# Expert weights in row pairs per partition, and rows turned with a column step of two

### What is the reference?

```python
gate = jnp.sum(jax.nn.one_hot(expert_id, N_EXPERTS, dtype=f32) * (p_grp * top_w)[..., None], axis=1)
hid = jax.nn.silu(jnp.einsum("td,edf->tef", t, w_eg)) * jnp.einsum("td,edf->tef", t, w_eu)
y = jnp.einsum("tef,efd->td", hid * gate[..., None].astype(hid.dtype), w_ed)
```

### What was edited?

A unit of gate and up weights now holds 256 neighbouring feature rows, two in each partition, in place of two blocks of 128 rows: a partition's part of one matrix is then one run of 2 KB in memory where it was two runs of 1 KB. The two transfers of a down unit each take 64 whole rows of 4 KB, where each took 128 half rows of 2 KB. As a partition now holds features 2p and 2p+1, each transpose takes every second column of a stretch of 256. In the weight tile the two gate rows come first and then the two up rows, so a matmul's 512 moving columns are two runs of 256 with 256 columns between them.

```diff
-        w_eg_u = a["w_exp_gate"].rearrange("l e (k p) f -> p (l e k) f", p=P)
-        w_eu_u = a["w_exp_up"].rearrange("l e (k p) f -> p (l e k) f", p=P)
+        w_eg_u = a["w_exp_gate"].rearrange("l e (j p i) f -> p (l e j) (i f)", p=P, i=2)
+        w_eu_u = a["w_exp_up"].rearrange("l e (j p i) f -> p (l e j) (i f)", p=P, i=2)
...
                         if q < 4:
-                            c = (l * NE + e) * KC + 2 * q
-                            dst = dst.rearrange("p (k i f) -> p k i f", k=2, i=2)
-                            sp.dma_start(dst[:, :, 0, :], w_eg_u[:, ds(c, 2), :]).then_inc(s_rawx[j % EXU], 16)
-                            sp.dma_start(dst[:, :, 1, :], w_eu_u[:, ds(c, 2), :]).then_inc(s_rawx[j % EXU], 16)
+                            c = (l * NE + e) * (KC // 2) + q
+                            for i, w_ in enumerate((w_eg_u, w_eu_u)):
+                                sp.dma_start(dst[:, 512 * i:512 * i + 512].rearrange("p (o n) -> p o n", o=1), w_[:, ds(c, 1), :]).then_inc(s_rawx[j % EXU], 16)
                         else:
                             c = (l * NE + e) * 2 + q - 4
 
-                            sp.dma_start(dst[:, 0:512], w_ed_u[ds(c * P, P), 0:512]).then_inc(s_rawx[j % EXU], 16)
-                            sp.dma_start(dst[:, 512:], w_ed_u[ds(c * P, P), 512:D]).then_inc(s_rawx[j % EXU], 16)
+                            for i in range(2):
+                                sp.dma_start(dst[i * HD:(i + 1) * HD, :], w_ed_u[ds(c * P + i * HD, HD), :]).then_inc(s_rawx[j % EXU], 16)
...
                         for k in range(KC):
-                            ins = tr(psf[:, k * P:(k + 1) * P], xg[:, e % 2, k * P:(k + 1) * P], ident)
+                            ins = tr(psf[:, k * P:(k + 1) * P], xg[:, e % 2, 2 * P * (k // 2) + k % 2:2 * P * (k // 2 + 1):2], ident)
...
                                 for q, (w, h) in enumerate(ws):
-                                    ins = mm(ps[:, 4 + e % 2, :], (xT_hi, xT_lo)[h][:, e % 2, k, :], w[:, 512 * kk:512 * kk + 512],
+                                    ins = mm(ps[:, 4 + e % 2, :].rearrange("p (i f) -> p i f", i=2), (xT_hi, xT_lo)[h][:, e % 2, k, :],
+                                             w.rearrange("p (i k f) -> p i k f", i=2, k=2)[:, :, kk, :],
                                              start=(k == 0 and q == 0), stop=(k == KC - 1 and q == 2))
```

### What did one profiled run look like?

One profiled execution on the slowest core, in us unless ns is written; L12 is line 12 of the kernel. 1 busy time (PEld: TensorE's weight loads), 2 busy tenths in 40 slices (PEclk: granted clock), 3 DMA queues, 4 the chain that ended last, 5 costly groups with the idle time before them and its releaser, 6 DMA issues. The chain is left out here.

```text
span 2015.7 us, 31581 instructions
## 1 busy us (share of the span) xinstructions
PE 1774.4 (88%) x11735; PEld 1546.7 (77%) x11735; DVE 1112.0 (55%) x1607; ACT 699.8 (35%) x1022; POOL 614.9 (31%) x414
## 2 busy tenths in 40 slices
PE   4899999999999995799659999999989999759990
PEld 0799999888898973667449999998879898647770
DVE  2357775555222255788673777655522322678885
ACT  2133332445000002677633333135420000237773
POOL 2443434322354440000114334333224445110001
PEclk8899999999999997899879999999999999869995
DMA  7322221212355566999772222231225556189985
GB/s 279 93 70 67 57 74 50 68 56 67 112 168 170 163 238 230 338 376 375 256 239 67 61 66 59 61 78 51 72 67 178 152 176 221 74 267 376 375 294 187
DMA packets 301809, 323.94 MB, mean 161 GB/s; under 512 B 46392, under 2 KB 244296, under 8 KB 301680
## 3 DMA queue, kind: packets, MB, share of 16 engines
q1 hardware_dynamic: 272992, 242.26, 38.3%
q10 hardware_dynamic: 21200, 52.65, 7.0%
q0 software_dynamic: 7488, 27.27, 3.6%
HBM read 288.22 MB, written 33.90 MB: 160 GB/s over the span
## 5 line engine op out<-in xcount | busy, mean ns | idle before, releaser
L797 POOL CAST w_hi<-raw 128x1024 fp32r<-128x1024 f32 (+1 forms) x173 | 171.6, 992 | 836.4 <-PE ps L1828 506.9
L1828 PE MATMUL ps<-hT_hi,w_hi 128*128 128x320 f32 x1728 | 401.9, 314 | 9.9 <-issue 4.0
L1828 PE MATMUL ps<-hT_hi,w_lo 128*128 128x320 f32 x1728 | 395.6, 310 | 0.0
L1828 PE MATMUL ps<-hT_lo,w_hi 128*128 128x320 f32 x1728 | 395.4, 310 | 0.0
L799 POOL TENSOR_TENSOR w_lo<-raw,w_hi 128x1024 fp32r<-128x1024 f32 (+1 forms) x173 | 375.2, 2169 | 25.6 <-issue 1.1
L1828 PEld LDWEIGHTS ps<-hT_hi,w_hi 128*128 128x128 f32 x1728 | 288.8, 189 | 18.7 <-issue 11.3
L1828 PEld LDWEIGHTS ps<-hT_lo,w_hi 128*128 128x128 f32 x1728 | 291.2, 189 | 0.0
L1828 PEld LDWEIGHTS ps<-hT_hi,w_lo 128*128 128x128 f32 x1728 | 290.7, 189 | 0.0
L830 POOL DMA_INDIRECT xg<-h_scratch,sidx x32 | 31.2, 975 | 398.8 <-PE ps L2271 281.5
L1127 ACT ACTIVATE sg<-ps 128x640 f32<-128x640 f32 x32 | 22.5, 704 | 359.3 <-PE ps L1828 359.3
L2280 PE MATMUL ps<-w_hi,xT_hi 128*128 128x512 f32 x256 | 109.7, 429 | 40.5 <-DVE w_lo L1734 40.5
(11 more groups left out here) (307 smaller groups left out, 3089.8 us busy)
## 6 DMA issues: line engine op xcount, KB each, us to landing
raw<-in_w_in SPq DMA_DIRECT2D x104, 512.0 KB, 4.1
raw<-in_w_ada SPq DMA_DIRECT2D x90, 512.0 KB, 6.6
raw_more<-in_w_exp_down SPq DMA_DIRECT2D x72, 256.0 KB, 6.9
raw<-in_w_exp_gate SPq DMA_DIRECT2D x68, 256.0 KB, 6.0
raw<-in_w_exp_up SPq DMA_DIRECT2D x68, 256.0 KB, 7.7
expert_scratch<-yo ACTq DMA_DIRECT2D x32, 512.0 KB, 6.2
raw_more<-in_w_exp_gate SPq DMA_DIRECT2D x60, 256.0 KB, 6.3
raw_more<-in_w_exp_up SPq DMA_DIRECT2D x60, 256.0 KB, 7.8
```

What stands on the lines that cost most here:

```text
L797: nc.gpsimd.tensor_copy(hi[:, 0:n], raw[:, slot, 0:n])
L1828: ins = mm(ps[0:m, 2 * b + c, 0:HT], w[:, k * m:(k + 1) * m], act_pair[h][:, chunk0 + k, HT * c:HT * (c + 1)], start=(k == 0 and i == 0), ...
```

### How fast was the old version?

| what | value |
|---|---|
| time, median of 3 runs | 2019.69 us (2012.65 to 2020.89) |
| span of the profiled execution | 2015.7 us |
| busy: PE, VectorE (DVE), ScalarE (ACT), GpSimd (POOL) | 1774.4, 1112.0, 699.8, 614.9 us |
| gate and up matmuls (L2280) in layer 0, in layer 1 | from 815.8 us, to 1961.5 us |
| weight transfers of the experts | 384 of 256 KB |
| median time from issue to landing: gate, up, down into the first six slots | 6.0, 7.7, 6.7 us |
| the same into the other six slots | 6.3, 7.8, 6.9 us |
| DMA packets of the program | 301809 for 323.94 MB |

### What did the forecast say?

The prediction took a loop of PE, ScalarE and VectorE, not weight transfers, to bound the expert stages. It summed 2019.7 - 2 (stage starts) + 1 (transposes) to about 2019 us, range 2005 to 2032 us.

### Faster or slower?

Run time went up by 3.1%.

The changed kernel takes 2084.69 us (median of 4 runs, 2070.53 to 2088.41) where the kernel before took 2019.45 us beside it (2012.65 to 2020.89). The ratio is 1.0313, with a 95% interval of 1.0291 to 1.0336: about 65 us slower. The forecast was no change, and the time lies far outside the range.

The account below looks back on a forecast made before the run.

Parts of the forecast that it names:

- A transfer that lands earlier is worth nothing: Expert stages: weights are requested twelve half-megabyte slots ahead, so landing a microsecond or two earlier only waits for its slot's turn.
- The rival by which full DMA engines pace the loop: Expert stages: full DMA engines pace without showing as a wait; 3% of 340 us gives 2009 us; faster by over 0.5%: 0.20.
- the 2 us to be given back at the start of the stages: Where an expert stage starts with a slot just freed, lighter transfers may return 2 us on both layers together.
- The change halves the packets and keeps the bytes: Expert weight transfers: half the packets, same bytes, with the count and size of copies, subtractions and matmuls untouched; -2 us.
- No engine waits for a weight transfer: Expert stages: the wait list shows no engine waiting for weights, although DMA engines are full (share 1.07, 377 GB/s).
- the loop of ScalarE, VectorE and PE: Expert stages: products, row turning, ScalarE's copies and VectorE's subtractions follow in a loop that sets the 10.94 us period.
- The side on which the time might be slower: Row transposes: strided loads double their 0.89 us, 28 us over 32 experts, giving 2048 us; slower by over 0.5%: 0.18.
- The estimate for it, within 0.03 us: Row transposes with a column step of two: eight stay within 0.03 us of 0.89 us, 1 us for 32 experts.

### Why was the prediction wrong?

The main cause of the measured 65 us is the new split of the down weights: each transfer writes 64 neighbouring partitions, and such transfers run at little more than half the rate: a 4 KB packet takes 271 ns in the changed kernel, where one of a transfer over all partitions takes 159. The kernel before with this part alone took 2087.89 us beside 2015.33 (ratio 1.0369, 1.0345 to 1.0394); the changed kernel with this part alone taken back took 2022.54 us (1.0033). That it is the set of partitions was shown by two runs with the same 64 rows of 4 KB to a transfer, from the same places in memory: spread over every second partition they gave 2022.98 us, packed into the two halves 2084.50 us. Of those 61.5 us a VectorE multiply that had to change with the packing can explain 6.6 at most.

The Trainium skill, "SBUF — State Buffer", section "Door 1: The DMA port swizzle", says that partitions 0 to 63 reach 8 of the 16 ports by which DMA writes SBUF, and states about 218 GB/s as their limit. The trace agrees with the size: read in slices of 3.5 us, the changed kernel falls to 204 to 230 GB/s once per expert, where no slice before was under 349. These slices hold some other transfers too. The same page of the Trainium skill, section "Can I just issue two DMAs to hit both halves?", says that two such transfers serialize and do not add up. The trace agrees here too: the two halves of a unit were issued one right behind the other, and the rate still fell. No run tried other sets of 64 partitions, so that the ports are the reason is the Trainium skill's account and not isolated here.

Point by point:

- A transfer that lands earlier is worth nothing, as weights are requested twelve slots ahead: right, as far as it went. With the down split taken back, the median gate and up landings fell from 6.0 and 7.7 to 4.6 and 5.5 us, and the time did not fall (2022.54 us beside 2015.33). The rival by which full DMA engines pace the loop, so that lighter transfers bring 2009 us, fell with it, and the 2 us to be given back at the start of the stages do not show.
- The change halves the packets and keeps the bytes, so its effect on the transfers lies between nothing and a small gain, put at -2 us: this is the step that failed. The down split alone cost 72.6 us (2087.89 - 2015.33). The step counted packets and bytes and did not ask where a transfer writes. One third of the weight bytes (1.05 of 3.15 MB for each expert) went from 2 KB packets of 86 ns to 4 KB packets of 271 ns, where 4 KB packets over all partitions take 159.
- No engine waits for a weight transfer, although the DMA engines are full (377 GB/s): both halves were read rightly, but only one conclusion was drawn, that faster transfers gain nothing. The other is that slower ones soon cost time. The kernel before moved 45.98 MB in 122 us, which at 10.9 us is 4.1 MB for each expert. At 277 GB/s that takes 14.8 us, and the late experts of the changed kernel take 15.0. The period passed from the loop of ScalarE, VectorE and PE to the transfers.
- The side on which the time might be slower was named as the strided turning of the rows, with 28 us. It was the wrong mechanism: the eight transposes went from 0.89 to 0.96 us in the chain, 0.07 us or 2.2 us for 32 experts. The estimate for it, within 0.03 us, was too low as well, but this term is small.

The sum by rows of the changed kernel: 24.0 us were lost before the first transposes of layer 1, 38.5 us more up to the last ones (62.5 - 24.0), and 5.5 us behind them, together the 68.0 us between the profiled spans. The sets of transposes keep the pace of the kernel before for the first eight experts of layer 0 and the first six of layer 1. The ring, which has a lead at the start, would explain that: at 305 GB/s the transfers fall short by about 0.8 MB an expert (4.1 - 10.9 x 0.305), and twelve half-megabyte slots last for about eight experts (6.3 / 0.8). This was worked out, and no run changed the ring.

A plain sum of rates falls short of the late period: 1.05 MB at 0.21 MB/us (the low slices) and the other 3.06 MB at 0.38 (the rate before) give 13.1 us, not 15.0. The missing part seems to lie in the packets of the other matrices, which share the engines with the down packets: those of gate and up went from 84 ns (with the down transfers taken back) to 122 ns at the same size. That each of them waits behind a slow write is likely but was not isolated.

What is left without the slow transfers, 7 us (1.0033, 1.0018 to 1.0047), is open in the main. With the down transfers taken back, the period of the late experts of layer 1 went from 10.90 us ((1951.20 - 1896.71) / 5) to 10.97 ((1953.71 - 1898.85) / 5), the 0.07 us of the transposes. From its first to its last transposes layer 0 took 165.6 us beside 165.0 before and layer 1 took 167.7 beside 167.0, so the experts account for about 1.3 us of the 7. Where the rest lies, no run shows.

### What carries over to other kernels?

A transfer's cost is not only its bytes and its packets but, as here, the set of partitions that it writes: cut a tile along the columns, or give each transfer every second partition, rather than halve the partitions. DMA engines that are full while nobody waits for them are a warning: here a faster transfer gained nothing and a slower one took over the period. And the busy share does not show it, as it was 1.07 at 377 GB/s and 1.05 at 277; read the GB/s, in slices short enough to separate the kinds of transfer, and the duration of a packet.

### What did the runs show of the hardware?

- The transfer with the longest landing was not the slow one. In the changed kernel the up weights landed after 16.2 us and the down weights after 11.7, as all stand in one queue; with the down split alone put into the kernel before, the unchanged up transfers went to 12.0 us.
- 64 partitions are not slow as such: 64 rows of 4 KB into every second partition ran at 159 ns a packet and 383 GB/s, as well as any transfer to 128.
- Beside the down transfers into halves, other transfers that write SBUF slowed and those that read it did not: the gathers' 4 KB packets went from 165 to 191 ns, the stores' stayed at 159.
- A weight load of TensorE that reads every second float32 takes longer: 209 ns in the median where a contiguous one took 141. The chain shows only 0.07 us for eight of them. The matmuls whose 512 moving columns became two runs of 256 kept their time (394 ns both times). The rows, after and before (count, least/median/most in ns, first and last start):

```profile
L2270 PEld LDWEIGHTS ps<-con,xg x256: 194/209/231, 810.2 to 2014.4; 128*128 128x128 f32 x128
L2271 PEld LDWEIGHTS ps<-con,xg x256: 137/141/231, 810.3 to 1951.9; 128*128 128x128 f32 x128
```
